# A 3x3 convolution that sums in PSUM, and two small jobs that change engines

**Profile.** How to read it: one execution, slowest core, us unless ns; L and a number is a source line. 1 busy time by engine, 2 the same in 40 slices (tenths; PEclk the granted TensorE clock), 3 DMA queues, 4 the chain that set the end, 5 groups by cost and what they waited for, 6 DMA issues and landing times.

```text
span 1607.1 us, 26340 instructions
## 1 busy us (share of the span) xinstructions
PE 1454.0 (90%) x10534; PEld 1401.7 (87%) x10534; DVE 1229.8 (77%) x1573; ACT 601.4 (37%) x1109; POOL 972.1 (60%) x535
## 2 busy tenths in 40 slices
PE   4999999999999999978697889898988978999997
PEld 2888999999989999967687888898888978999996
DVE  4643463579978973369998899999999997888867
ACT  5321443321367772243322323333233333333324
POOL 0111113540324541336797899999999979999960
PEclk9999999999999999999798899999999988999999
DMA  9744124432454684201011121121212244333203
GB/s 320 276 176 165 40 106 150 138 109 70 141 155 127 197 289 149 84 30 53 15 68 42 53 71 56 68 83 51 74 57 68 81 189 174 127 111 117 82 28 118
DMA packets 92108, 181.03 MB, mean 113 GB/s; under 512 B 20172, under 2 KB 53524, under 8 KB 89684
## 3 DMA queue, kind: packets, MB, share of 16 engines
q1 hardware_dynamic: 88100, 169.72, 30.8%
q10 hardware_dynamic: 3456, 7.87, 1.3%
q0 software_dynamic: 432, 1.77, 0.3%
HBM read 140.99 MB, written 38.35 MB: 112 GB/s over the span
## 4 chain that ended last, share of the span: by engine, by line
PE 47%; DVE 26%; issue 11%; POOL 11%; ACT 3%; DMA 1%; SPq 0%; DVEq 0%; ACTq 0%; POOLq 0%
PE ps L2935 20%; DVE fa L2677 15%; PE ps L2937 10%; POOL wL L1622 5%; PE ps L3191 5%; PE ps L1413 5%; DVE fa L2679 4%; PE ps L3194 2%; DVE fa L2675 1%; POOL fl0T L1616 1%; DVE fa L2674 1%; POOL sumQ L1631 1%; DVE fa L2707 1%; PE ps L2864 1%; POOL fl1T L1616 1%
## 5 line engine op out<-in xcount | busy, mean ns | idle before, releaser
L2677 DVE SCALAR_TENSOR_TENSOR fa<-G,cst,fa 128x1024 f32<-128x1024 f32 x176 | 370.9, 2108 | 4.7
L2935 PE MATMUL ps<-hH,wH 128*128 128x384 f32 x696 | 238.2, 342 | 1.2 <-DVE hL L2272 1.2
L1539 POOL TENSOR_TENSOR wL<-raw,wH 128x1024 fp32r<-128x1024 f32 x32 | 80.2, 2507 | 259.2 <-ACT wH L1859 258.7
L2937 PE MATMUL ps<-hL,wH 128*128 128x384 f32 x696 | 233.5, 335 | 0.0
L1622 POOL TENSOR_TENSOR wL<-sumQ,wH 128x512 fp32r<-128x512 f32 x120 | 208.2, 1746 | 32.9 <-ACT wH L2107 32.9
L1622 POOL TENSOR_TENSOR wL<-raw,wH 128x512 fp32r<-128x512 f32 x90 | 167.2, 1867 | 12.6 <-ACT wH L2107 12.6
L2935 PE MATMUL ps<-hH,wL 128*128 128x384 f32 x696 | 158.5, 335 | 0.0
L2107 ACT ACTIVATE wH<-sumQ 128x512 fp32r<-128x512 f32 x120 | 75.0, 626 | 187.1 <-PE ps L3191 83.3
L2935 PEld LDWEIGHTS ps<-hH,wH 128*128 128x128 f32 x696 | 131.2, 188 | 8.8 <-issue 6.7
L3191 PE MATMUL ps<-hH,wH 128*128 128x288 f32 x480 | 134.8, 295 | 2.9 <-POOL wL L1622 2.9
L3194 PE MATMUL ps<-hL,wH 128*128 128x288 f32 x480 | 134.7, 296 | 0.0
(11 more groups left out here) (447 smaller groups left out, 4349.8 us busy)
## 6 DMA issues: line engine op xcount, KB each, us to landing
raw<-wts SPq DMA_DIRECT2D x103, 512.0 KB, 4.2
araw<-wts SPq DMA_DIRECT2D x48, 512.0 KB, 6.3
p_d<-fa SPq DMA_DIRECT2D x22, 576.0 KB
X<-xT SPq DMA_DIRECT2D x8, 1152.0 KB, 13.5
kv<-tok_d SPq DMA_DIRECT2D x16, 512.0 KB, 5.3
fs0B<-p_d SPq DMA_DIRECT2D x9, 576.0 KB, 6.3
tok_d<-stage ACTq DMA_DIRECT2D x18, 256.0 KB, 2.1
gb<-grow_d SPq DMA_DIRECT2D x18, 256.0 KB, 4.2
```

The lines of the kernel that those rows point to most:

```text
L1539: nc.gpsimd.tensor_tensor(weight(1, u4), raw[:, u4 % RAW, :], weight(0, u4).bitcast(F32), ALU.subtract).then_inc(s["wl_ready"], 1)
L2677: last = V.scalar_tensor_tensor(dst, src, w(3 * dy + dx), dst, ALU.mult, ALU.add)
L2935: last = M(out, lhs, rh[:, c], start=(k == 0 and not lo), stop=(lo and k == kts - 1))
L2937: M(out, lhs, rl[:, c], start=False, stop=False)
```

**Starting point.**

- time, median of 3: 1608.76 us
- profiled execution: its time, its span: 1608.97 us, 1607.1 us
- busy over the span: PE, DVE, ACT, POOL: 1454.0, 1229.8, 601.4, 972.1 us
- busy in 780 to 820 us (first up steps): PE, DVE, POOL: 23.31, 37.87, 31.21 us of 40
- busy in 820 to 860 us: PE, DVE, POOL: 30.55, 35.83, 36.36 us of 40
- busy in 1060 to 1100 us (steady up steps): PE, DVE, POOL: 34.80, 36.24, 38.84 us of 40
- busy in 1300 to 1340 us (from up to down): PE, DVE, POOL: 27.30, 35.83, 30.01 us of 40
- busy in 1420 to 1460 us (down steps): PE, DVE, POOL: 38.05, 31.97, 39.77 us of 40
- largest parts of the chain that ended last: PE `ps` L2935 20%, DVE `fa` L2677 15%, PE `ps` L2937 10%

**Reference program.**

```python
def conv_glu(h, row_len, w_up, ffn_conv_w, w_down):
    u, gt = jnp.split(h @ w_up, 2, axis=-1)
    gt = grid_conv3x3(gt, ffn_conv_w, row_len)   # depthwise 3x3, float32
    return (jax.nn.gelu(gt) * u) @ w_down
```

**Patch.** The convolution of every gate block but the first sums in PSUM banks 2 to 5 (four banks of 256 columns, the context's 128 columns behind those of bank 2), and ScalarE's gelu reads it there and writes `fa`. Up products keep two pairs of banks, 0 and 3. The product P7 is no longer copied out by ScalarE and added to P5's copy by GpSimd: VectorE adds it from PSUM (`c22_sum`), and GpSimd keeps the multiplication. The low parts of T1 to T4, the inputs of the down products, move from GpSimd to VectorE. The places of the row operations among the taps change, and so do the banks of the tail.

```diff
     def up_bank(m, p):
-        return {P5: 0, P3: 0, P2: 1}.get(p, 2 if m % 2 else 3)
+        first, second = (0, 3) if m % 2 else (3, 0)
+        return second if p in (P5, P3, P2) else first
...
+    conv_acc = ps[:, 2:6, 0:4 * GRID].rearrange("p b (r c) -> p b r c", c=GRID)
+    conv_ctx = ps[:, 2, 4 * GRID:4 * GRID + CTX]
...
             def c22(m):
                 f = gate_of(m)
-                after(pool, "copied", 4 * m + 4)
-                gp.tensor_tensor(copy_u3[:], copy_u3[:], copy_p5[:], ALU.add).then_inc(s["p22_done"], 1)
                 after(pool, "p22_done", 2 * m + 1)
                 pool.wait_ge(s["gelu_done"], f + 1)
-                gp.tensor_tensor(fa[:, f % 3, HT:T], fa[:, f % 3, HT:T], copy_u3[:], ALU.mult).then_inc(s["p22_done"], 1)
+                gp.tensor_tensor(fa[:, f % 3, HT:T], fa[:, f % 3, HT:T], copy_p5[:], ALU.mult).then_inc(s["p22_done"], 1)
-            def chunk_low(c, name):
...
             def gelu(f):
                 act.wait_ge(s["fc_done"], f + 1)
-                A(fa[:, f % 3, :], fa[:, f % 3, :], ACT.Gelu_apprx_tanh).then_inc(s["gelu_done"], 1)
+                if not f:
+                    A(fa[:, 0, :], fa[:, 0, :], ACT.Gelu_apprx_tanh).then_inc(s["gelu_done"], 1)
+                    return
+                A(fa[:, f % 3, 0:LAT].rearrange("p (b n) -> p b n", b=4), ps[:, 2:6, 0:4 * GRID], ACT.Gelu_apprx_tanh)
+                A(fa[:, f % 3, LAT:T], conv_ctx, ACT.Gelu_apprx_tanh).then_inc(s["gelu_done"], 1)
...
             def conv9(f, beside={}):
-                dst = fa[:, f % 3, 0:LAT].rearrange("p (r c) -> p r c", c=GRID)
-                dctx = fa[:, f % 3, LAT:T]
+                if f:
+                    dve.wait_ge(s["gelu_done"], f)
+                    if f == 1:
+                        dve.wait_ge(side_free[(B_FFN + 2) % 2], (B_FFN + 2) // 2 + 1)
+                    dst, dctx, rows = conv_acc, conv_ctx, lambda ap: ap.rearrange("p (b r) c -> p b r c", b=4)
+                else:
+                    dst, dctx, rows = fa[:, 0, 0:LAT].rearrange("p (r c) -> p r c", c=GRID), fa[:, 0, LAT:T], lambda ap: ap
...
+            def c22_sum(m):
+                after(dve, "copied", 3 * m + 2)
+                after(dve, "prod_done", FORMS * m + P7 + 1)
+                k = 2 * up_bank(m, P7)
+                V.tensor_tensor(two(copy_p5[:]), two(copy_p5[:]), ps[:, k:k + 2, 0:HN], ALU.add).then_inc(s["p22_done"], 1)
...
-            for f in range(6, FB - 1):
-                conv9(f, {1: (c21, f - 3), 7: (c12, f - 2)})
-                c11(f - 2)
+            for f in range(5, FB):
+                conv9(f, {0: (c21, f - 3)})
+                if f < FB - 1:
+                    c12(f - 2)
+                    c22_sum(f - 2)
+                    c11(f - 2)
...
                     if c < GROUPS:
-                        if m % 2 and p in (P5, P3, P7):
-                            part_low(c, {P5: "B11", P3: "B22", P7: "B21"}[p])
+                        if m % 2:
+                            part_low(c, PARTS[p])
...
             for m in range(UP_STEPS):
                 for p in range(FORMS):
-                    if p == P1 and m > 1:
-                        after(pe, "out_done", 3 * (m - 2) + 3)
-                    if p in (P5, P2):
+                    if p == P1 and m:
+                        after(pe, "out_done", 3 * (m - 1) + 2)
+                    if p == P5:
                         if m:
-                            after(pe, "out_done", 3 * (m - 1) + (1 if p == P5 else 2))
+                            after(pe, "out_done", 3 * (m - 1) + 3)
+                    if p == P2:
+                        after(pe, "out_done", 3 * m + 1)
```

More of the change, by code:

```diff
@@ L323, in build @@
     T4h, T4l, T4s = T4[:, :, HT:T], T4[:, :, 0:HT], X[:, 4:8, 0:HT]
-    copy_x, copy_p5, copy_u2, copy_u3 = (place(n, [P, HT], F32, blk(b) + BLK // 2)
-                                         for n, b in (("copy_x", 8), ("copy_p5", 9), ("copy_u2", 10), ("copy_u3", 11)))
+    copy_x, copy_p5, copy_u2 = (place(n, [P, HT], F32, blk(b) + BLK // 2)
+                                for n, b in (("copy_x", 8), ("copy_p5", 9), ("copy_u2", 10)))
     sumQ = [place(f"sumQ{k}", [P, 512], F32, 229344 - 4096 + 2048 * k) for k in range(2)]
@@ L461, in up_bank @@
     def up_bank(m, p):
-        return {P5: 0, P3: 0, P2: 1}.get(p, 2 if m % 2 else 3)
+        first, second = (0, 3) if m % 2 else (3, 0)
+        return second if p in (P5, P3, P2) else first
     def down_bank(m, p, q):
-        a, b = ((3, 0), (1, 2)) if (m - UP_STEPS) % 2 == 0 else ((1, 2), (3, 0))
+        a, b = ((1, 2), (3, 0)) if (m - UP_STEPS) % 2 == 0 else ((3, 0), (1, 2))
         return (b if p in (P5, P3, P2) else a)[q]
@@ L474, in tail_free @@
     def tail_free(ob):
-        return side_free[ob % 2], (S0 + 1 - ob % 2) // 2 + ob // 2 + 1
+        return side_free[(S0 + ob) % 2], (S0 + ob) // 2 + 1
+    conv_acc = ps[:, 2:6, 0:4 * GRID].rearrange("p b (r c) -> p b r c", c=GRID)
+    conv_ctx = ps[:, 2, 4 * GRID:4 * GRID + CTX]
     def units(eng, lo, hi, body):
@@ L553, in build @@
     NORM2 = [(k, FIRST) for k in range(3)] + [(k, ALL) for k in range(3, KT)] + [(k, REST) for k in range(3)]
-    END_SIDE = 0
+    END_SIDE = (S0 + 6) % 2
     def kk_bank(t):
@@ L1657, in c22 @@
                 f = gate_of(m)
-                after(pool, "copied", 4 * m + 4)
-                gp.tensor_tensor(copy_u3[:], copy_u3[:], copy_p5[:], ALU.add).then_inc(s["p22_done"], 1)
                 after(pool, "p22_done", 2 * m + 1)
                 pool.wait_ge(s["gelu_done"], f + 1)
-                gp.tensor_tensor(fa[:, f % 3, HT:T], fa[:, f % 3, HT:T], copy_u3[:], ALU.mult).then_inc(s["p22_done"], 1)
-            def chunk_low(c, name):
-                read = {"T1": 2, "T2": 4, "T3": 3, "T4": 4}[name]
-                input_low(4 + 7 * c + PARTS.index(name) + 1, 4 + 4 * c + read, fl[c % 2][name][:],
-                          fs[c % 2][name][:], fh[c % 2][name][:])
+                gp.tensor_tensor(fa[:, f % 3, HT:T], fa[:, f % 3, HT:T], copy_p5[:], ALU.mult).then_inc(s["p22_done"], 1)
             after(pool, "h_ready", len(NORM2))
@@ L1695, in _ @@
             for m in range(1, STEPS - 1):
-                c = (m - UP_STEPS) // 2 + 1
-                ahead = m > UP_STEPS and m % 2 and c < GROUPS
                 form_low(FORMS * m + S3)
[L1699 to L1702, removed]
                 form_low(FORMS * m + A12)
-                if ahead:
-                    chunk_low(c, "T2")
                 sum_1(m + 1)
@@ L1708, in _ @@
                 form_low(FORMS * m + A22)
[L1709 to L1712, removed]
                 form_low(FORMS * (m + 1) + A11)
                 form_low(FORMS * (m + 1) + S1)
-                if ahead:
-                    chunk_low(c, "T4")
                 if m < UP_STEPS:
                     c22(m)
-                if m == UP_STEPS - 1:
-                    chunk_low(0, "T1")
                 form_low(FORMS * (m + 1) + S2)
                 sum_4(m + 1)
-                if m == UP_STEPS - 1:
-                    chunk_low(0, "T2")
                 sum_3(m + 1)
@@ L2147, in _ @@
             gelu(0)
-            CONV_END = {0: {P2: 1}, 1: {P7: 2}, 2: {P6: 3}, 3: {P5: 4}, 4: {P1: 5, P2: 6}, UP_STEPS - 1: {P3: FB - 1}}
+            GELU = {0: {P7: 1}, 1: {P6: 2}, 2: {P5: 3, P2: 4}}
+            GATE = {0: {P7: 2}, 1: {P6: 3}, 2: {P5: 4, P2: 5}}
             for m in range(UP_STEPS):
                 for p in range(FORMS):
-                    if p in (P1, P5, P6, P7):
-                        copy_out(m, p, {P1: copy_x, P5: copy_p5, P6: copy_u2, P7: copy_u3}[p])
+                    if p in (P1, P5, P6):
+                        copy_out(m, p, {P1: copy_x, P5: copy_p5, P6: copy_u2}[p])
                     else:
@@ L2157, in _ @@
                     form_high(FORMS * m + p + 4)
-                    f = CONV_END.get(m, {P2: m + 2}).get(p)
+                    f = GELU.get(m, {P3: m + 2}).get(p)
                     if f is not None:
                         gelu(f)
-                        if f < FB - 1:
-                            gate_in(f + 1)
+                    f = GATE.get(m, {P2: m + 3}).get(p)
+                    if f is not None and f < FB:
+                        gate_in(f)
                     if m == UP_STEPS - 1:
@@ L2671, in conv9 @@
                     for dx in range(3):
-                        src = gs[:, dy:dy + ROWS, dx:dx + GRID]
+                        src = rows(gs[:, dy:dy + ROWS, dx:dx + GRID])
                         if not dy and not dx:
@@ L2699, in row_1 @@
             def row_1(m, p, copy, n, lo):
-                after(dve, "copied", 4 * m + n)
+                after(dve, "copied", 3 * m + n)
                 after(dve, "prod_done", FORMS * m + p + 1)
@@ L2753, in part_low @@
             def part_low(c, name):
-                after(dve, "form_sum", 4 + 4 * c + {"B11": 1, "B22": 3, "B21": 4}[name])
```

(53 more changed lines are left out.)

**Forecast.** The prediction took VectorE and GpSimd, pacing each other, to bound the up steps while TensorE waits; 1608.8 - 50 (nineteen steps) - 30 (first steps), with zero for the down steps, gave about 1528 us, range 1500 to 1565.

**Effect.** New time over old: 0.9493, so faster.

The kernel after takes 1527.83 us (median of 4 runs, 1524.04 to 1531.89) against 1608.88 us for the kernel before (1607.78 to 1612.47): ratio 0.9493, 95% interval 0.9457 to 0.9529. The profiled execution took 1531.26 us, its span 1529.4 us.

The account below looks back on a forecast made before the run.

Parts of the forecast that it names:

- VectorE's row operations: Up steps of the kernel before: TensorE waits for them; a step repeats every 25.14 us, its seven products need 22.1 us.
- A tap in PSUM of 1.25 to 1.35 us: Up steps: a tap of 1024 falls from 2108 ns, scaled from 576 elements in 741 ns with one tensor in PSUM.
- TensorE then sets the step, at 22.1 to 22.6 us: Steady up steps: VectorE's work falls from about 23 to some 16 us, so TensorE's products set the step.
- the tighter order: Up steps, two bank pairs: each row operation follows its product within the next product; some 2 us to spare after eight taps.
- the price of slow taps: Up steps: if a PSUM tap still takes 2.1 us, VectorE needs some 28 us a step, about 1660 us; slower 0.04.
- 2.7 us less in nineteen steps, 50 us: Up steps: with TensorE setting the step, each of nineteen steps is about 2.7 us shorter, 50 us in all.
- 25 to 35 us more in the first steps: First up steps, TensorE busy 23 and 31 of 40 us: paced by the same taps, they give back 25 to 35 us.
- between 8 us won and 8 lost: Down steps: GpSimd loses two low parts per step, VectorE gains them at up to 2.2 us each; zero in the sum.
- The addition of P7 on VectorE: Up steps: the new addition costs VectorE 0.74 us within some 16 us a step; GpSimd loses one addition.

**Why the prediction was right, and where its terms were off.**

The forecast was 1528 us; 1527.83 us was measured. The direction, the mechanism and the sum were right; two terms of the sum were off and made up for each other.

**The main cause.** In the up steps of the kernel before, each tap of the convolution (VectorE, both tensors in SBUF) and each operation of GpSimd kept the other out, so both engines were over 90% busy with operations of mostly 1.8 to 2.3 us that need about 1.3. With the sum in PSUM a tap reads only one tensor from SBUF and both run side by side: a tap of 1024 columns fell from 2108 to 1289 ns, a low part of 512 columns on GpSimd from 1940 to 1302 ns, VectorE's results came in time, and a step fell from 25.14 us to TensorE's own 22.1 to 22.6 us. With nothing but the taps put back into SBUF, the kernel took 1676.96 us, more than the 1612.22 us of the kernel before beside it. With the kernel before left as it was but for GpSimd's sums and low parts, cut to 32 of 512 columns (the rest left out), the tap in SBUF took 1308 ns and the kernel 1528.32 us in its one run. So neither SBUF as the place of the sum nor the number of taps was the cost, but the meeting of the two engines.

TensorE's waits for this reached it by two ways. From 916 to 1295 us of the kernel before, fifteen steps:

```profile
ACT fa L2093 <- DVE fa L2677: 121.3, 16, 8.8
...
PE ps L3191 <- ACT copy_x L2131: 24.5, 15, 3.0
PE ps L3191 <- DVE fa L2707: 15.2, 15, 1.7
```

The prediction named VectorE's row operations as what TensorE waits for. They were 15.2 us of it; the larger part, 24.5 us, was for ScalarE's copy of P1's product, which stood behind a gelu that had waited for the last tap of a convolution. Shorter taps end both waits.

The chain of the kernel before shows the exclusion without any run. While the low part of the up products' T1, an operation of 2304 columns, ran on GpSimd for 6.17 us, a tap of 1024 columns took as long, and ended 1.1 us after it. The tap, in the chain that ended last (start us, us, what):

```profile
766.16 6.09 DVE fa L2677
```

GpSimd's operation, in its timeline:

```profile
764.99 6.17 POOL L1616 TENSOR_TENSOR T1l<-T1s,T1h 128x2304 fp32r<-128x2304 f32 x1
```

The Trainium skill, page "SBUF — State Buffer", section "SBUF: two separate sides", says of the ports that VectorE and GpSimd share: "The shared pair is an exclusive lock, not a bandwidth split". It counts VectorE's operations with two SBUF inputs among those that need it, against a GpSimd operation that reads SBUF. These traces agree: 2108 ns with two tensors in SBUF, 1289 ns with one.

**A tap in PSUM of 1.25 to 1.35 us, read from the row operations of 741 ns.** Right: 1289 ns. The row to look for was one of another operation that already had an operand in PSUM beside the same busy GpSimd, and whose length matched its columns.

**TensorE then sets the step, at 22.1 to 22.6 us, although only two pairs of banks are left for the products.** Right: TensorE was busy for 339.00 of 339 us in fifteen steps, and VectorE even waited 0.8 us for TensorE before the first row operation of a step. That the tighter order leaves little room was right too: with the taps in SBUF under the same order a step took 28.5 to 30.0 us and the kernel 1676.96 us, close to the 28 us and 1660 us that the prediction gave as the price of slow taps. That closeness is partly luck: the taps then took 1.80 us and not the 2.1 us assumed, and 1.6 us of a step came from TensorE's granted clock, 0.91 on the mean beside its waits of about 5 us, for which the price had no term.

**2.7 us less in nineteen steps, 50 us, and 25 to 35 us more in the first steps.** The first term was a little low: 3.0 us a step where the step was 22.12 us. The second was much too large. From P6 of the first step to P6 of the last one, 499.4 us became 436.5 us in one execution and 429.0 us in another: 63 to 70 us less, and only 12 to 19 us of that beyond 51 us (nineteen steps of 2.7). The step that failed: low shares of TensorE, 23 and 31 of 40 us, were all put down to the taps that the change shortens. The largest wait there is another one, alike in both kernels. In the waits from 780 to 880 us of the kernel after:

```profile
ACT G L2066 <- DVE fa L2667: 15.9, 1, 15.9
PE ps L3194 <- issue: 15.7, 1, 15.7
```

and from 780 to 900 us of the kernel before:

```profile
ACT G L2087 <- DVE fa L2677: 15.9, 1, 15.9
PE ps L3191 <- issue: 15.7, 1, 15.7
PE ps L3191 <- ACT copy_x L2131: 12.7, 3, 6.9
```

ScalarE waits 15.9 us for the first gate block's convolution before it copies out the first product, and TensorE stands still for 15.7 us meanwhile. That block sums in SBUF in both kernels, and its eight taps take 2946 ns each, as GpSimd forms low parts of 2304 columns for the up products beside them, 6.1 us each (T1 to T3 of that stage, not the down products' parts that the change moves).

The 22.2 us that the first four steps did give came in part from TensorE's clock, for which the forecast had no term. The four steps before and after, in the columns of the steady steps:

```profile
796.00:916.00 120.00, 99.35 (x672) 97.62 (x672) 110.14 (x71) 35.28 (x59) 104.58 (x54) 0.89 0.16 55
795.00:893.00 98.00, 91.99 (x671) 91.17 (x672) 79.51 (x85) 36.79 (x63) 69.55 (x51) 0.97 0.21 74
```

TensorE is busy for 7.4 us less with as many matmuls. Its granted clock, which changes between two levels (1.2 and 2.4 GHz), was 0.89 of the higher one on the mean before, with waits of up to 6.9 us for ScalarE's copies in these steps, and 0.97 after. The other 14.8 us are shorter waits.

**Nothing said of the passage to the down products.** A term was missing: 27.5 us from P6 of the last up step to the first down product became 17.4 us. In the kernel before ScalarE waited there for the end of the last convolution, to make its gelu, before it could copy the product out that TensorE needed (waits from 1290 to 1352 us of the kernel before: us in total, times, longest):

```profile
ACT fa L2093 <- DVE fa L2677: 19.5, 2, 11.5
...
PE ps L3191 <- ACT copy_u L2131: 8.8, 1, 8.8
```

With shorter taps the convolution ends earlier. The kernel before with GpSimd's operations cut, in which the gelu stands where it stood, needed 16.5 us for this passage. With the low parts of T1 to T4 put back on GpSimd it stayed at 17.4 us: the move had no part in it. The new place of the gelu was not tried by itself.

**Down steps: between 8 us won and 8 lost.** Right, and so was its reason. GpSimd's share fell from 39.77 to 28.84 of 40 us, VectorE's rose from 31.97 to 39.02, TensorE's stayed near 38. The down products took 241.2 us before and 237.4 and 240.2 us after. With the low parts put back on GpSimd they took 242.5 us, and the kernel 1533.07 us.

**The addition of P7 on VectorE** was counted as a small cost to VectorE and a relief for GpSimd, neither on the path. Put back on ScalarE and GpSimd it left the time at 1527.53 us: right.

The errors cancel: 75 to 85 us were forecast for the up steps and 63 to 70 us came, while the 10 us of the passage and 1 to 4 us in the down products were not counted. That the forecast came within 1 us is partly luck; its mechanism is not.

**What to carry to other kernels.**

Where VectorE and GpSimd are both nearly full in the same stretch, compare an operation's length there with that of the same operation where the other engine rests, before taking either for the limit: a place in PSUM for one operand of the VectorE operation can free both engines at once. Price the new order at the old lengths too, since the banks that the sums take tighten it: here that is the difference between 5% won and 4% lost. And low shares of an engine at a stage's start are not yet a term of a sum; look up which wait makes them.

**What the runs showed of the hardware beyond what was expected.**

Short operations pay the whole of the other engine's: a tap of 128 columns took 1392 ns with the taps in SBUF beside GpSimd, and 346 ns with GpSimd's operations cut.

The first tap of a block, with one tensor operand, became slower in PSUM: for 1024 columns 753 ns from SBUF to SBUF in the fifteen steady steps of the kernel before (754 ns with GpSimd cut), 1287 ns into PSUM. The Trainium skill, page "VectorE: DVE Perf Modes", section "Why PSUM operands drop a tier", says that float32 runs at the basic rate with any operand in PSUM; the two numbers agree.

In one profiled execution of the kernel after the matmuls of the steady up steps were 0.134 us apart, in another and in three variants 0.132 us, at a granted clock of 1.00 in all. That makes 22.59 or 22.12 us a step. The spacing also changed inside an execution: in the first a product took 3.16 us up to 851 us and 3.23 us from 871 us on; with P7's copy and addition put back on ScalarE and GpSimd it took 3.22 to 3.23 us in the second step and 3.16 us from the fourth on. TensorE had waited in between each time. The cause was not found.
